# A conformer-like block on eight cores: the sixteen attention heads taken in another order

**Profile.** How to read it: one execution, slowest core, us unless ns; L and a number is a source line. 1 busy time by engine, 2 the same in 40 slices (tenths; PEclk the granted TensorE clock), 3 DMA queues, 4 the chain that set the end, 5 groups by cost and what they waited for, 6 DMA issues and landing times.

```text
span 3446.6 us, 51293 instructions; the slowest of 8 cores (3272.5 to 3446.6 us)
## 1 busy us (share of the span) xinstructions
PE 3312.8 (96%) x19909; PEld 1772.5 (51%) x19909; DVE 1086.3 (32%) x1946; ACT 561.2 (16%) x1034; POOL 273.6 (8%) x521
## 2 busy tenths in 40 slices
PE   4999999999987999999999999999999999999997
PEld 1444444444445544444444436777755566666654
DVE  3412121212254322121202063345654222122175
ACT  3000000000122100000000032346642000000032
POOL 0000000000000000000000000000001101101110
PEclk9999999999998999999999999999999999999998
DMA  6544444444365444444544434444446665566674
GB/s 157 86 74 75 79 80 74 74 80 79 62 136 134 87 73 81 79 74 74 80 78 75 74 65 87 74 82 89 89 80 132 108 101 103 99 102 103 99 141 122
DMA packets 109683, 313.66 MB, mean 91 GB/s; under 512 B 18240, under 2 KB 31488, under 8 KB 109312
## 3 DMA queue, kind: packets, MB, share of 16 engines
q0 software_dynamic: 74560, 270.70, 46.8%
q1 hardware_dynamic: 34880, 39.60, 3.9%
HBM read 569.36 MB, written 11.57 MB: 169 GB/s over the span
## 4 chain that ended last, share of the span: by engine, by line
PE 91%; DVE 4%; DMA 2%; issue 1%; SPq 1%; ACT 1%; DVEq 0%; POOL 0%; ACTq 0%; POOLq 0%
PE bank L427 49%; PE bank L448 23%; PE bank L538 6%; PE bank L530 4%; PE bank L653 2%; PE bank L678 2%; PE bank L579 1%; PE bank L488 1%; PE bank L555 1%; DVE t1acc_l L921 1%; SPq L1280 1%; DVE X_l L933 1%; PE bank L478 1%; DMA W_l<-wg 1%; DVE H_l L979 1%
## 5 line engine op out<-in xcount | busy, mean ns | idle before, releaser
L448 PE MATMUL bank<-A_l,W_l 128*128 128x512 bf16 (+1 forms) x4224 | 844.1, 361 | 6.7 <-DVE H_l L979 6.2
L448 PEld LDWEIGHTS bank<-A_l,W_l 128*128 128x128 bf16 x4224 | 411.3, 98 | 437.0 <-issue 19.7
L427 PE MATMUL bank<-X_l,W_l 128*128 128x512 bf16 x2816 | 623.6, 383 | 8.6 <-DVE X_l L933 6.3
L427 PE MATMUL bank<-SX_l,W_l 128*128 128x512 bf16 x2816 | 608.8, 379 | 0.0
L979 DVE SCALAR_TENSOR_TENSOR H_l<-bank,H_l 128x512 f32<-128x512 f32 (+1 forms) x576 | 371.9, 646 | 408.1 <-PE bank L448 405.2
L959 DVE TENSOR_TENSOR A_l<-bank,t1silu_l 128x512 bf16<-128x512 f32 x176 | 121.7, 691 | 1079.2 <-PE bank L427 1079.2
L427 PEld LDWEIGHTS bank<-X_l,W_l 128*128 128x128 bf16 x2816 | 276.5, 98 | 356.4 <-issue 30.3
L427 PE MATMUL bank<-Y_l,W_l 128*128 128x384 bf16 x2816 | 459.1, 326 | 0.4 <-DVE Y_l L933 0.4
L427 PEld LDWEIGHTS bank<-SX_l,W_l 128*128 128x128 bf16 x2816 | 275.5, 98 | 332.0
L427 PEld LDWEIGHTS bank<-Y_l,W_l 128*128 128x128 bf16 x2816 | 275.4, 98 | 183.2 <-issue 1.5
L755 ACT ACTIVATE t1silu_l<-bank 128x512 f32<-128x512 f32 x176 | 105.1, 597 | 1576.6 <-PE bank L427 1576.5
(11 more groups left out here) (104 smaller groups left out, 1609.4 us busy)
## 6 DMA issues: line engine op xcount, KB each, us to landing
W_l<-gu POOLq DMA_DIRECT2D x264, 512.0 KB, 5.6
W_l<-dn POOLq DMA_DIRECT2D x132, 512.0 KB, 5.7
W_l<-wi POOLq DMA_DIRECT2D x62, 512.0 KB, 5.9
H_l<-xT SPq DMA_DIRECT2D x16, 1024.0 KB, 18.0
W_l<-wg POOLq DMA_DIRECT2D x26, 576.0 KB, 6.5
W_l<-wo POOLq DMA_DIRECT2D x26, 512.0 KB, 7.0
out<-H_l SPq DMA_DIRECT2D x8, 768.0 KB, 3.7
B_l<-s_fr SPq DMA_DIRECT2D x8, 384.0 KB, 8.5
```

Of the source, the lines that this page charges most:

```text
L427: ins = nc.tensor.matmul(bank[b0 + half][:, 0:w], lhsT=wt[:, c * 128:(c + 1) * 128], rhs=XN[ph][:, c, a:a + w], start=c == 0, stop=c == 15)
L448: ins = nc.tensor.matmul(bk[:, 0:w], lhsT=wt[:, col:col + 128], rhs=f["a"][:, jl, a:a + w], start=jl == 0, stop=jl == nj - 1)
```

**Old kernel.**

- median of 3 executions: 3442.46 us (3440.87 to 4072.18)
- profiled execution: 3447.64 us, span 3446.6 us on core 5 (a late core)
- late cores 1, 3, 5, 7: 3436.4 to 3446.6 us
- early cores 0, 2, 4, 6: 3272.5 to 3276.4 us
- granted TensorE clock: 0.985 to 0.987 on every core
- PE busy: 3312.8 us, 96% of the span
- DVE, ACT, POOL busy: 1086.3, 561.2, 273.6 us

**Task.**

```python
def chunked_relpos_attention(q, k, v, rel_bias):      # 8 heads, band of 576 keys
    ...
    s = jnp.einsum('bcihd,bcjhd->bchij', qc, kb).astype(jnp.float32) * (Dh ** -0.5)
    s = s + bias[None, None]
    s = jnp.where(valid[None, :, None, None, :], s, NEG_INF)
    pr = jax.nn.softmax(s, axis=-1)
    o = jnp.einsum('bchij,bcjhd->bcihd', pr.astype(v.dtype), vb)

def forgetting_attention(q, k, v, f_logit):           # 8 heads, all earlier keys
    F = jnp.cumsum(jax.nn.log_sigmoid(f_logit.astype(jnp.float32)), axis=1)
    ...
        s = jnp.einsum('bihd,bjhd->bhij', q[:, q0:q1], k[:, :q1]).astype(jnp.float32) * scale
        s = s + Ft[:, :, q0:q1, None] - Ft[:, :, None, :q1]
        s = jnp.where(mask[None, None], s, NEG_INF)
        pr = jax.nn.softmax(s, axis=-1)
        outs.append(jnp.einsum('bhij,bjhd->bihd', pr.astype(v.dtype), v[:, :q1]))

h = h + 0.5 * swiglu(rms_norm(h, g_ffn1[i]), w_ffn1_gu[i], w_ffn1_down[i])
z = rms_norm(h, g_mix[i]) @ w_in[i]                   # q, k, v of both kinds, and f
h = h + concat(o_a, o_b) @ w_out[i]
h = h + 0.5 * swiglu(rms_norm(h, g_ffn2[i]), w_ffn2_gu[i], w_ffn2_down[i])
h = h + jax.nn.sigmoid(rms_norm(h, g_ple[i]) @ w_ple_gate[i]) * (p[i] @ w_ple_proj[i])
```

**Change tried.** The heads come in the order 0, 1, 2, 8, 3, 9, 4, 10, 11, 5, 12, 13, 6, 14, 15, 7. Everything that went by the parity or number of the head (the two buffers, their semaphores, the group counter) goes by its position in that list. The write of the forgetting sums to HBM and the wait for it stand before position 3, where head 8 now is. What a head computes is the same.

```diff
+HEADS = [0, 1, 2, 8, 3, 9, 4, 10, 11, 5, 12, 13, 6, 14, 15, 7]
+POS = {h: i for i, h in enumerate(HEADS)}
@@ head_units
-    for h in range(16):
+    for h in HEADS:
...
-                                  first=first, last=last, g=h * len(groups) + gi,
+                                  first=first, last=last, g=POS[h] * len(groups) + gi,
@@ role
     def q_of(h):
-        return Q0 if early and h == 0 else Qr[h % 2]
+        return Q0 if early and h == 0 else Qr[POS[h] % 2]
...
@@ fill_plan
-        for h in range(15):
-            steps = [(pc, s, (128 if pc["kind"] == "v" else pc["p"]["n"])) for pc in head_pieces[h + 1] for s in range(pc["steps"])]
+        for h in HEADS[:15]:
+            steps = [(pc, s, (128 if pc["kind"] == "v" else pc["p"]["n"])) for pc in head_pieces[HEADS[POS[h] + 1]] for s in range(pc["steps"])]
...
@@ turn_copy
-            if u["h"] >= 9:
+            if POS[u["h"]] >= 4:
                 ACT.wait_ge("d_fr", at("d_fr", 0))
@@ terms (SP queue)
-            if h >= 2 and not (early and h == 2):
-                SP.wait_ge("sa", at("sa", last_unit[h - 2]))
+            if POS[h] >= 2 and not (early and POS[h] == 2):
+                SP.wait_ge("sa", at("sa", last_unit[HEADS[POS[h] - 2]]))
@@ attention (SP queue)
-            for h in range(2, 16):
-                if h == 4:
+            for h in HEADS[2:]:
+                if POS[h] == 3:
                     SP.wait_ge("row", at("row", "b"))
                     nb = NB * 8
                     nc.sync.dma_start(out=dram["s_fr"][0:nb], in_=FB["row"][0:nb, :]).then_inc(S["d_fr"], tick("d_fr", 0, 16))
-                if h == 8:
                     SP.wait_ge("d_fr", at("d_fr", 0))
                 terms(h)
...
-                    SP.wait_ge("pv", at("pv", last_unit[h - 2]))
+                    SP.wait_ge("pv", at("pv", last_unit[HEADS[POS[h] - 2]]))
```

More of the change, by code:

```diff
@@ L206, in q_of @@
     def q_of(h):
-        return Q0 if early and h == 0 else Qr[h % 2]
+        return Q0 if early and h == 0 else Qr[POS[h] % 2]
     def k_of(h):
-        return K0 if early and h == 0 else Kr[h % 2]
+        return K0 if early and h == 0 else Kr[POS[h] % 2]
     def v_of(h):
-        return V0 if early and h == 0 else Vr[h % 2]
+        return V0 if early and h == 0 else Vr[POS[h] % 2]
     def b_of(h):
-        return B0 if early and h == 0 else Br[h % 2]
+        return B0 if early and h == 0 else Br[POS[h] % 2]
     bank = dram["banks"]
@@ L553, in scores @@
                 if not early and h >= 8:
-                    PE.wait_ge(f"d_kl{h % 2}", at(f"d_kl{h % 2}", h))
+                    PE.wait_ge(f"d_kl{POS[h] % 2}", at(f"d_kl{POS[h] % 2}", h))
             ins = nc.tensor.matmul(bk[0:kw, 0:w], lhsT=k_of(h)[:, kb * 128:kb * 128 + kw], rhs=q_of(h)[:, u["q0"]:u["q1"]],
@@ L569, in values @@
                 if not early and h >= 8:
-                    PE.wait_ge(f"d_vl{h % 2}", at(f"d_vl{h % 2}", h))
+                    PE.wait_ge(f"d_vl{POS[h] % 2}", at(f"d_vl{POS[h] % 2}", h))
                 if h == 0:
@@ L643, in outproj @@
                         PE.wait_ge("vc", at("vc", n_piece - 1))
-                        PE.wait_ge("kq", at("kq", max(pc["n"] for pc in head_pieces[15] if pc["kind"] != "v")))
+                        PE.wait_ge("kq", at("kq", max(pc["n"] for pc in head_pieces[HEADS[15]] if pc["kind"] != "v")))
                     elif len(seq) == 1:
@@ L649, in outproj @@
                     wt = tile_of(pass_key("out", g, i, d))
-                    need = [u["g"] for u in units if u["last"] and u["h"] == 15 and u["grp"][0][0] < a + w][-1]
+                    need = [u["g"] for u in units if u["last"] and u["h"] == HEADS[15] and u["grp"][0][0] < a + w][-1]
                     PE.wait_ge("cp", at("cp", need))
@@ L803, in evacuate @@
             ACT.wait_ge("proj", at("proj", n))
-            if early and h == 1:
+            if early and POS[h] == 1:
                 for g in range(3):
@@ L1088, in score_terms @@
             DVE.wait_ge("qk", at("qk", n))
-            DVE.wait_ge(f"d_bt{h % 2}", at(f"d_bt{h % 2}", h))
+            DVE.wait_ge(f"d_bt{POS[h] % 2}", at(f"d_bt{POS[h] % 2}", h))
             if n >= 3:
@@ L1284, in terms @@
         def terms(h):
-            sem = f"d_bt{h % 2}"
-            if h >= 2 and not (early and h == 2):
-                SP.wait_ge("sa", at("sa", last_unit[h - 2]))
+            sem = f"d_bt{POS[h] % 2}"
+            if POS[h] >= 2 and not (early and POS[h] == 2):
+                SP.wait_ge("sa", at("sa", last_unit[HEADS[POS[h] - 2]]))
             if h < 8:
@@ L1338, in attention @@
                         SP.wait_ge(f"d_vs{i}", at(f"d_vs{i}", 14 + i))
-                    SP.wait_ge("pv", at("pv", last_unit[h - 2]))
+                    SP.wait_ge("pv", at("pv", last_unit[HEADS[POS[h] - 2]]))
                     SP.wait_ge("ones", at("ones", "ring"))
-                    s = h % 2
+                    s = POS[h] % 2
                     nc.sync.dma_start(out=Kr[s][:, 0:1024], in_=dram["s_k"][h - 8]).then_inc(S[f"d_kl{s}"], tick(f"d_kl{s}", h, 16))
```

**Effect.** The kernel needs nearly the same time, 0.36% less.

| | before | after |
|---|---|---|
| median (of so many executions) | 3446.2 us (10) | 3432.5 us (12) |
| ratio, 95% interval | | 0.9964 (0.9955 to 0.9972) |
| profiled execution | 3447.64 us | 3435.91 us |
| late cores 1, 3, 5, 7 in the profile | 3441.9, 3436.4, 3446.6, 3439.4 | 3429.3, 3428.0, 3429.2, 3434.9 |

The ratio of 0.9964 is a gain of 0.36%, or 12.4 us (9.6 to 15.5).

What follows compares the result with a forecast made beforehand. Late cores set the end, with TensorE the bound in attention beside projections. From 3442.5 us, 6 us for the last head and about 1 us at the output projection's start gave 3435.5 us, 3429 to 3442 in 8 of 10 cases.

Steps and rivals of the forecast that it cites:

- last head shorter: End of late cores' attention: forgetting head 15 alone lasts 22.1 us, banded head 7 alone would last 10 us.
- its columns that now run elsewhere: Last head, late cores: TensorE's own work is 9.6 us in head 15 and 3.4 us in head 7.
- gaps closed in the other heads: Heads with a projection beside them: at most the 2.5 us of TensorE gaps can go; nothing counted.
- clock behind the last head: First output-projection group: about 1 us more gain, out of 1.7 us above the later pace.
- The last head would shrink from 22.1 to 10 us: Last head alone: TensorE's waiting for VectorE and ScalarE falls from 12.5 to 6.5 us, gain 6 us.
- the two ends of groups: Banded head 7 standing last: about 1.5 us on top of 8.4 us for its 14 units, 10 us.
- In those heads the order matters little.: Heads beside a projection: TensorE busy 217.5 of 220 us, same work in any order, at most 2.5 us can go.
- A shorter thin stretch: Less waiting before the output projection: its first group, 4.35 us against 2.66 later, gives back about 1 us.
- The strongest way to the other side: Forgetting heads behind short banded ones wait for parked K, V or sums, 1 to 2 us on five heads; about 3444 us.
- the 1.7 us at the start of the output projection: First group of 16 matmuls took 4.35 us where 2.66 is the later pace; about 1 us expected back.

Runs made afterwards that it cites:

- the four experiments: Four kernels beside the kernel before, one chip: only head 7 moved last 0.998, only mixing 0.9981, whole change again 0.9973, V copies cut for heads 9 to 15 0.9989.
- its second profile: The changed kernel run again with no edit, against the kernel before on the same chip: 0.9973 of before (0.9963 to 0.9984), 9.3 us.

**Why the prediction was right about the last head and wrong about the size.**

Two things made the kernel faster. The main cause is the length of the one head that has no projection of a next head beside it: it is now banded head 7 and no longer forgetting head 15, and that gives 6.6 us net. The second is the mixed order of the other heads, which closed some 3.6 us of TensorE's waits in them. About 1.0 us was lost again to a lower clock. All this is on the four late cores (1, 3, 5 and 7), which set the time.

Alone, forgetting head 15 with its 29 units took 22.7 us of TensorE's time line on the late cores in the mean; banded head 7 with its 14 units takes 10.15. TensorE's own work in them is far less. At 0.056 us for 128 columns (12 such matmuls of the projection stand 0.67 us apart from the next line) the forgetting head has 174 blocks of 128 columns (81 of scores, 81 of values, 6 of masks, 6 of transposes), 9.7 us, and the banded one 66 (30, 30 and 6), 3.7 us. The rest is waiting for VectorE and ScalarE:

```profile
PE bank L579 <- ACT P_l L822: 6.6, 17, 1.2
```

is what the waits of the kernel before show for TensorE between 2519 and 2550 us on core 5 (us in total, times, longest), and the changed kernel has in the same stretch

```profile
PE bank L581 <- ACT P_l L821: 2.7, 7, 0.9
PE bank L599 <- DVE Ob_l L1119: 0.7, 2, 0.3
```

(These waits are less than the real idle time, since the modelled ends of pipelined matmuls reach into it.) With head 7 alone moved to the end and the other heads left in their old order, the kernel took 0.998 of the time before, and the attention 5.9 us less. With the mixed order and a forgetting head still last it took 0.9981, and the attention 5.8 us less. Both together gave 9.3 us less on the same chip. So by itself each half is worth about the same, and the two overlap by 2.4 us.

Point by point, in the attention of the late cores, means of four, from the first copy of an output to the last:

| | forecast | measured |
|---|---|---|
| last head shorter | 12.1 | 12.6 |
| its columns that now run elsewhere (worked out) | -6.2 | -6.0 |
| gaps closed in the other heads (what remains) | 0, at most 2.5 | 3.6 |
| clock behind the last head | +1 | -1.0 |
| sum | 7 | 9.2 |

The columns are priced at the pace of 128-wide matmuls. At that of 384-wide ones (0.1625 us) the second row is some 0.2 us less, and the third as well.

The time that was forecast, 3435.5 us, came within 3.0 us of the measured 3432.5, although the gain was 12.4 us and not 7. That is luck: the forecast started from 3442.5 us, the median of three executions, and ten give 3446.2. The sum for the attention, 7 against 9.2, also has two errors of opposite sign in it.

- **The last head would shrink from 22.1 to 10 us, for a net gain of 6.** Right: 22.7 to 10.15 us, less the 6.0 us of columns, 6.6 us. The forecast scaled 0.76 us a unit by the mean time of VectorE's score terms (0.44 us against 0.555) and added 1.5 us for the two ends of groups. The 10 us came out; no row shows the 1.5 us by itself, so whether each part holds is open.
- **"In those heads the order matters little."** This is the step that failed: the forecast put at nothing what the order does in the heads that have a projection beside them, with 2.5 us as the most. From the first copy to the last head they got 6.0 us of columns more and became only 2.4 us longer, so 3.6 us of gaps closed. With the mixed order and a forgetting head last they became 4.3 us shorter at equal columns. The prediction had read TensorE's 217.5 us busy in 220 and taken the missing 2.5 us for an upper bound. But a busy sum with modelled ends hides short gaps. The pace shows them: a banded head beside a banded projection and a forgetting head beside a forgetting one took 26.46 + 29.9 = 56.4 us, and the same columns as a banded head beside a forgetting projection and a forgetting head beside a banded one took 23.08 + 32.6 = 55.7 us. That is 0.7 us for each such exchange, and the whole change makes four of them, 2.8 us. The rest, within a few tenths, is in the three forgetting heads that still have a forgetting projection beside them (10, 12 and 14): in the mean of the late cores they took 1.1 us less, together, than three such heads before.
- **Where those gaps are.** An estimate from the paces in this trace (0.056 us for 128 columns, 0.1625 for 384, and 0.216 for 512, the median in the kernel before) gives 26.4 and 23.1 us of matmuls for the banded heads: they have no gaps. It gives 28.9 us for a forgetting head beside a forgetting projection, which took 29.9 to 30.3 behind another forgetting head and 29.2 to 29.5 behind a banded one (30.5 at most for head 10). So a good part of the gaps is made where one forgetting head follows another. There are seven such places before and three after.
- **Why those gaps.** There VectorE has the outputs of the old head (1.04 us) and the last copy of V for the new one (0.68 us) in front of the next score terms, and scores run only two units ahead. A forgetting head with a forgetting projection beside it gives about 1 us of TensorE work a unit, two units are 2 us, and the score terms then came 2.13 us apart. TensorE waited 0.49 us there at head 11 of the kernel before. A forgetting head beside a banded projection gives 1.13 us a unit (32.8 / 29), and the same delay of 2.13 us at head 13 of the changed kernel costs 0.28 us; a banded head gives 1.6 to 1.9 us a unit, and there is no wait at its start. With the copies of V left out for heads 9 to 15 of the kernel before, the forgetting heads 9 to 14 fell by some 0.4 us each, 2.7 us in all, and the 0.49 us wait was gone. So the copies carry a good part of this. That the outputs carry the rest was not tried.
- **A shorter thin stretch would give back some of the lower clock at the start of the output projection.** Wrong in sign. The estimate rested on core 5, where the first 16 matmuls took 4.35 us before. On cores 1, 3 and 7 they took 2.76 before, and after the change 3.84 to 4.42 on all four. So 1.0 us was lost in the mean, not gained: nearly all of it on cores 1, 3 and 7. The granted clock of core 5 in the changed kernel:

```profile
2519.00:2524.00 5.00, 3.68 (x50) 2.76 (x48) 3.93 (x12) 2.07 (x7) 0.53 (x1) 1.00 0.26 29
2524.00:2528.00 4.00, 2.60 (x21) 1.33 (x18) 3.19 (x10) 2.03 (x7) 0.00 (x0) 0.94 0.49 98
2528.00:2532.00 4.00, 3.24 (x19) 1.86 (x19) 2.05 (x7) 2.21 (x6) 0.00 (x0) 0.50 0.01 2
2532.00:2536.00 4.00, 4.00 (x22) 2.12 (x20) 0.93 (x3) 0.40 (x1) 0.12 (x1) 0.71 0.01 4
2536.00:2541.00 5.00, 5.00 (x32) 3.03 (x31) 0.75 (x3) 1.12 (x3) 0.94 (x2) 1.00 0.78 121
```

  (Columns: length, busy PE, PEld, DVE, ACT, POOL, clock, DMA share, GB/s.) The clock falls to 0.50, the 1.2 GHz level, after some 7 us in which TensorE waited between short pieces of work, and is back at 2.4 GHz while the output projection runs without a gap. The Trainium skill, "TensorE: Matmul & The Clock Gate", section "What's actually happening", says that "the default state is throttled, and activity releases the throttle". These rows agree: the low stretch begins 7 us into the thin one and ends in the dense one. Where it fell differs from core to core and profile to profile: from 2519 to 2545 us the mean clock was 0.93, 0.87, 0.87 and 0.80 on cores 1, 3, 5 and 7 of the kernel before, and 0.87 on all four in the changed one. The fall hits the end of the attention, where TensorE waits anyway, or the dense start of what follows. With a banded head last, 10 us of thin work, it was partly the latter on all 12 late cores profiled; with a forgetting head last, 21 to 23 us, on one of 12.
- **The strongest way to the other side, parked K and V or sums not yet loaded, was not seen.** Between 2100 and 2518 us the only wait of TensorE in the changed kernel's list, on core 5, is one that the kernel before has too:

```profile
PE bank L612 <- ACT Y_l L832: 1.6, 1, 1.6
```

  On cores 1, 3 and 7 there is one more, new with this order: 0.7 to 0.9 us in head 10, in the middle of the projection of head 11's V. Nothing that the profile shows ended it, so its cause stays open.
- **What stays open.** The first comparison gives 12.4 us (interval 9.6 to 15.5), the attention of the profiled executions 9.2. With both kernels on one chip the comparison gave 9.3 us (5.5 to 12.7), and 9.4 to 9.8 on each late core. So 9.2 us are placed, and the split of them into the last head, the columns, the gaps and the clock comes from the four profiled late cores of each kernel. Whether the first comparison holds some 3 us more, or only the spread of what follows the attention on the slowest core (892.6 to 900.7 us behind the last copy before, 892.7 to 899.8 in the two profiles after), these runs don't tell. Open are also the 1.1 us by which the mixed order shortened a forgetting head that stands last: it stood behind a banded head then, as the heads that have fewer gaps do, and the clock was higher on three of the four cores.

**What to carry to other kernels.**

The last piece of a pipelined loop has no next piece to fill its waits, so put there the one whose dependent chain is shortest, and count the gain as its shorter length less the work that moves elsewhere (12.6 - 6.0 us here). In this loop the large filler went to the heads that wait (the forgetting ones), and fewer of them followed each other; such an exchange can still gain at a "99% busy" engine: look at the pace of whole repeats with equal columns (55.7 against 56.4 us), not at the busy sum. A term that rests on one core is checked on the others first: the 1.7 us at the start of the output projection, of which 1 us was to come back, were there on one late core of four.

**What the runs showed of the hardware that was not expected.**

- **The pace of matmuls.** 16 matmuls of 384 columns with a weight load each take 2.60 us at the full clock, 0.1625 us each (kernel before, core 1), and 12 of 128 columns 0.67 us, 0.056 us each (core 5):

```profile
2543.69 2.76 PE L653 MATMUL bank<-Y_l,W_l 128*128 128x384 bf16 x16
2546.29 0.33 PE L597 MATMUL bank<-ident,Ob_l 128*128 128x128 bf16 x3
```

```profile
2397.74 0.83 PE L530 MATMUL bank<-W_l,X_l 128*128 128x128 bf16 x12
2398.41 0.33 PE L555 MATMUL bank<-Q_l,K_l 128*128 128x384 bf16 x1
```

  The Trainium skill, "TensorE: Matmul & The Clock Gate", section "Wait — 56ns, not 53.3ns?", puts the spacing at columns / 2.4 GHz plus about 2.5 ns. By that, an estimate is 162.5 ns for 384 columns and 55.8 ns for 128, and the trace agrees (0.1625 and 0.056 us).
- **One late core is slower behind the attention.** On the chip of the four experiments core 5 of the kernel before had a median of 3441.9 us, the other late cores 3436.3 to 3436.5. In the profile of the kernel with only head 7 moved, core 5 ended at 3443.4 us and the others at 3429.6 to 3432.9. There its TensorE waited 10.3 us for weights after 2545 us:

```profile
PE bank L680 <- DMA W_l<-wg: 10.3, 5, 3.0
```

  In the other profiles the slowest late core had such waits too, 4.1 us before (core 5), 4.5 in the changed kernel (core 7) and 6.4 in its second profile (core 5), and the late cores beside it 1.3 us at most. So the metric, which takes the slowest core, carries a few us of waits for weights behind the attention.
